# Four edits at the latents, the sample's value product and the place of the modulation tiles in a two-layer attention step

**Trace summary.** One profiled execution on the slowest core, in us unless ns is written; L12 is line 12 of the kernel. 1 busy time (PEld: TensorE's weight loads), 2 busy tenths in 40 slices (PEclk: granted clock), 3 DMA queues, 4 the chain that ended last, 5 costly groups with the idle time before them and its releaser, 6 DMA issues.

```text
span 1077.7 us, 19750 instructions
## 1 busy us (share of the span) xinstructions
PE 1048.5 (97%) x7628; PEld 911.2 (85%) x7628; DVE 709.9 (66%) x1530; ACT 480.0 (45%) x1080; POOL 356.2 (33%) x213
## 2 busy tenths in 40 slices
PE   8999999999999999999999999999999999999996
PEld 5787796878888888899999779687888888889995
DVE  2848997666889778465273899766688842326526
ACT  3535555343544434524453555534354444452431
POOL 1434635030123322434624463503012322243440
PEclk9999999999999999999999999999999999999998
DMA  9654122311114454314634112231111431121432
GB/s 358 234 153 143 60 78 69 94 40 40 41 60 161 153 176 157 117 60 148 226 112 146 50 57 82 69 93 40 40 40 59 161 97 57 60 79 60 151 134 83
DMA packets 36669, 114.20 MB, mean 106 GB/s; under 512 B 5592, under 2 KB 8248, under 8 KB 35680
## 3 DMA queue, kind: packets, MB, share of 16 engines
q1 hardware_dynamic: 35264, 110.43, 30.5%
q10 hardware_dynamic: 1312, 2.51, 0.6%
HBM read 105.80 MB, written 7.12 MB: 105 GB/s over the span
## 4 chain that ended last, share of the span: by engine, by line
PE 83%; DVE 9%; ACT 2%; POOL 2%; issue 1%; DMA 1%; SPq 1%; DVEq 0%; ACTq 0%
PE pj L776 19%; PE pj L778 18%; PE pj L777 18%; PE po L1112 4%; PE turned L1084 4%; PE ps L1057 3%; PE ps L1024 2%; PE pj L982 2%; PE pj L948 1%; PE pj L956 1%; DVE oa_s L1709 1%; PE ps L1033 1%; DMA bias_p<-in_wts 1%; DVE wide L1709 1%; PE pj L967 1%
## 5 line engine op out<-in xcount | busy, mean ns | idle before, releaser
L776 PE MATMUL pj<-h_hi,w_hi 128*128 128x272 f32 (+1 forms) x1528 | 455.8, 298 | 2.3 <-POOL w_lo L2020 2.0
L778 PE MATMUL pj<-h_lo,w_hi 128*128 128x272 f32 (+1 forms) x1528 | 446.6, 292 | 0.0
L777 PE MATMUL pj<-h_hi,w_lo 128*128 128x272 f32 (+1 forms) x1528 | 444.6, 291 | 0.0
L2020 POOL TENSOR_TENSOR w_lo<-ring,w_hi 128x1024 fp32r<-128x1024 f32 x99 | 247.4, 2499 | 485.6 <-ACT w_hi L1200 485.4
L776 PEld LDWEIGHTS pj<-h_hi,w_hi 128*128 128x128 f32 x1528 | 289.4, 189 | 13.7 <-issue 9.1
L777 PEld LDWEIGHTS pj<-h_hi,w_lo 128*128 128x128 f32 x1528 | 289.7, 190 | 0.6
L778 PEld LDWEIGHTS pj<-h_lo,w_hi 128*128 128x128 f32 x1528 | 288.9, 189 | 0.1
L1200 ACT ACTIVATE w_hi<-ring 128x1024 fp32r<-128x1024 f32 x99 | 105.1, 1061 | 76.5 <-PE pj L778 57.4
L1827 DVE CUSTOM_DVE_ANT_0 squares<-ring,silu_c 128x1024 f32<-128x1024 f32 x64 | 92.6, 1446 | 10.7 <-DMA ring<-in_wts 9.4
L1785 DVE TENSOR_SCALAR probs<-probs,inv 128x128 f32<-128x128 f32 (+4 forms) x136 | 81.5, 599 | 4.8
L2056 POOL TENSOR_TENSOR logit<-logit 128x272 f32<-128x272 f32 x32 | 30.1, 941 | 140.9 <-ACT logit L1287 140.9
(11 more groups left out here) (289 smaller groups left out, 1656.6 us busy)
## 6 DMA issues: line engine op xcount, KB each, us to landing
ring<-in_wts SPq DMA_DIRECT2D x150, 512.0 KB, 3.6
wide<-in_xT SPq DMA_DIRECT2D x4, 1088.0 KB, 7.4
wide<-in_wts SPq DMA_DIRECT2D x6, 512.0 KB, 15.4
ring<-in_wts SPq DMA_DIRECT2D x6, 384.0 KB, 3.1
x_between<-wide ACTq DMA_DIRECT2D x8, 272.0 KB, 2.0
wide<-x_between SPq DMA_DIRECT2D x2, 1088.0 KB, 5.6
bias_p<-in_wts SPq DMA_DIRECT2D x4, 512.0 KB, 13.2
bias_p<-bias_rows SPq DMA_DIRECT2D x1, 2048.0 KB, 8.1
```

What stands on the lines that cost most here:

```text
L776: pe.matmul(out, hi, h_hi[:, k, cols], start=(k == first), stop=False)
L777: pe.matmul(out, lo, h_hi[:, k, cols], start=False, stop=False)
L778: return pe.matmul(out, hi, h_lo[:, k, cols], start=False, stop=(k == stop))
L2020: pool.tensor_tensor(lo, w(splits[n]), hi.bitcast(F32), ALU.subtract).then_inc(s_wlo, 1)
```

**Timings so far.**

- median of three runs: 1081.99 us (1079.5 to 1084.49)
- profiled execution: 1079.5 us, of which the span is 1077.7 us
- PE busy: 1048.5 us (97%)
- DVE busy: 709.9 us (66%)
- ACT busy: 480.0 us (45%)
- POOL busy: 356.2 us (33%)
- mean granted TensorE clock: 0.990

**Reference program.**

```python
shift, scale, gate = split(silu(c) @ w_ada + b_ada, 3)
h = rmsnorm(x, g_norm) * (1 + scale) + shift
cq, ckv, kr, ga, qb, kb, vb, qi, ki, wi, gb, ma, mb = split(h @ w_in)
q = rmsnorm(cq, g_qnorm) @ w_uq                    # 8 heads, 64 + 32 rotary columns
k_nope, v = split(rmsnorm(ckv, g_kvnorm) @ w_ukv)  # the rotary key rope(kr) is shared by the heads
oa = softmax(q_nope k_nope + rope(q_rope) rope(kr)) v      # latent attention, causal by chunks of 64
score = sum_h wi[h] * relu(qi[h] ki)               # indexer; the top k keys of each query are kept
ob = softmax(qb kb * scale + bias, on those keys) vb       # sparse attention
m = sigmoid(ma) * ((oa * silu(ga)) @ w_oa) + sigmoid(mb) * ((ob * silu(gb)) @ w_ob)
x = x + gate * (m @ w_out)
```

**Patch.** Four edits. `ada_places`: the first four modulation tiles go to slots 14 to 17, one each, and from slot 18 on only every fourth slot takes two. `s_kr8`: the eight copies of the rotary key stand together behind the gates of the two `gb` tiles, with one count at their end. The sums of squares stand together behind all ten projections of the latents. The sample's value product is issued head by head, sixteen products of 32 columns in place of eight of 64.

```diff
@@ -156,7 +156,7 @@
 def ada_places(layer):
 
     first = attention_slots().index([("dp", 0, 0), ("dp", 4, 0)])
-    where = [first + d for d in range(2 * NH) for _ in range(1 + d % 2)]
+    where = list(range(first - 4, first)) + [first + d for d in range(2 * NH) for _ in range(2 if d % 4 == 1 else 1)]
     places = {}
     for n, j in zip(ada_tiles(layer), where):
         places.setdefault(j, []).append(n)
@@ -583,7 +583,7 @@
         per_layer = {
             s_par: 64, s_cache: 112, s_raw: 2, s_swp: 1, s_wtn: 1, s_vb: 2, s_vbf: 2, s_vtn: 2, s_gahi: 8, s_galo: 4, s_galo1: 4,
             s_gbhi: 8, s_gblo: 8, s_mhi: 16, s_mlo: 16, s_xsq: 16, s_xsum: 14, s_xst: 2, s_xrt: 2, s_iq: 4, s_kx: 2,
-            s_kxc: 1, s_kr8: NH, s_wi: 1, s_isc: 32, s_irl: 32, s_iac: 32, s_sel: 4, s_gin: 32, s_gad: 16, s_gat: 16, s_lat: 10,
+            s_kxc: 1, s_kr8: 1, s_wi: 1, s_isc: 32, s_irl: 32, s_iac: 32, s_sel: 4, s_gin: 32, s_gad: 16, s_gat: 16, s_lat: 10,
             s_lsq: 5, s_lst: 5, s_lrt: 2, s_lno: 2, s_ctc: 1, s_kv: 8, s_qn: 8, s_qrw: 4, s_qsw: 4, s_qr: 4, s_qap: 2, s_qac: 2,
             s_sco: NS, s_max: NS, s_exp: NS, s_pro: NS, s_ptt: NS, s_ptc: NS, s_pv: NS, s_oat: 1, s_oev: uses, s_qkb: 10,
             s_mth: 32, s_m: 16, s_xup: 16, s_gch: 3, s_kio: 16, s_xld[0]: 16, s_xld[1]: 16}
@@ -912,8 +912,13 @@
                     pe.wait_ge(s_irl, at(s_irl, len(isteps)))
                     pe.transpose(pt[0][0:TS, 0:P], raw_v[:, TP:NT], ident[:, :]).then_inc(s_vtn, 1)
 
-                    def sum_squares(n):
-
+                    for kind, n in (("ckv", 2), ("cq", 3)):
+                        for t in range(n):
+                            for b in range(2):
+                                project((kind, t, b))
+
+                    pe.wait_ge(s_irl, at(s_irl, len(isteps)))
+                    for n in range(5):
                         pe.wait_ge(s_lsq, at(s_lsq, n + 1))
                         for b in range(2):
                             out = ps[:, b, 0:HF] if n < 2 else pt[b][:, 0:HF]
@@ -921,22 +926,9 @@
                                              start=(n in (0, 2)), stop=(n in (1, 4)))
                         last.then_inc(s_lst, 1)
 
-                    for t in range(2):
-                        for b in range(2):
-                            project(("ckv", t, b))
-                    for t in range(3):
-                        for b in range(2):
-                            project(("cq", t, b))
-                            if t == 1 and b == 0:
-                                pe.wait_ge(s_irl, at(s_irl, len(isteps)))
-                            if t and not b:
-                                sum_squares(t - 1)
-                    sum_squares(2)
                     for t in range(EARLY_GB):
                         for b in range(2):
                             project(("gb", t, b))
-                            if t == 0:
-                                sum_squares(3 + b)
 
 
                     pe.wait_ge(s_lno, at(s_lno, 1))
@@ -1052,7 +1044,7 @@
                         elif kind == "mp":
                             if h == 0 and i == 0:
                                 pe.wait_ge(s_qr, at(s_qr, 4))
-                                pe.wait_ge(s_kr8, at(s_kr8, NH))
+                                pe.wait_ge(s_kr8, at(s_kr8, 1))
                                 pe.wait_ge(s_kv, at(s_kv, 8))
                             pe.matmul(out[:, 0:n], q_mla[0:96, h, P * i:P * i + P], k_mla[0:96, h, 0:n],
                                       start=True, stop=False)
@@ -1137,10 +1129,10 @@
                         pe.wait_ge(s_oev, at(s_oev, ends[last_ms] + 1))
                         loaded("uvs", 0)
                         wt = w((layer, "uvs", 0))[:, 0:1024].rearrange("p (c n) -> p c n", c=2)
-                        for t in range(NH // 2):
+                        for hh in range(NH):
                             for c in range(2):
-                                last = pe.matmul(po[:, 2 * TS * t:2 * TS * t + 2 * TS], wt[:, c, P * t:P * t + P],
-                                                 oa_s[:, c, 2 * TS * t:2 * TS * t + 2 * TS], start=(c == 0), stop=(c == 1))
+                                last = pe.matmul(po[:, TS * hh:TS * hh + TS], wt[:, c, P * (hh // 2):P * (hh // 2) + P],
+                                                 oa_s[:, c, TS * hh:TS * hh + TS], start=(c == 0), stop=(c == 1))
                         last.then_inc(s_oat, 1)
 
                     def output(job):
@@ -1351,8 +1343,6 @@
                         if n >= 3:
                             act.wait_ge(s_lst, at(s_lst, n - 2))
                         act.activation(squares[:, n % 3, :], dst, ACT.Square).then_inc(s_lsq, 1)
-                        for h in range(2 * n, min(2 * n + 2, NH)):
-                            act.activation(k_mla[64:96, h, :], kr[64:96, 0:TP], ACT.Copy).then_inc(s_kr8, 1)
                     act.wait_ge(s_lst, at(s_lst, 2))
                     act.activation(rstd[0].rearrange("p (b t) -> p b t", b=2), ps[:, :, 0:HF], ACT.Sqrt,
                                    bias=eps[:, :], scale=1.0 / KVL).then_inc(s_lrt, 1)
@@ -1365,6 +1355,10 @@
                         for b in range(2):
                             gate(("gb", t, b))
                         prepare()
+
+                    for h in range(NH):
+                        last = act.activation(k_mla[64:96, h, :], kr[64:96, 0:TP], ACT.Copy)
+                    last.then_inc(s_kr8, 1)
 
                     act.wait_ge(s_kio, at(s_kio, 16))
                     for t in range(4):
```

**Outcome.** The edit cost 2.9% of the run time.

The changed kernel takes **1111.41 us** (median of 4 runs, 1109.14 to 1112.08) against 1080.78 us for the kernel before on the same chip (4 runs, 1079.5 to 1084.49): a ratio of 1.029, 95% interval 1.025 to 1.032. It is slower by 30.6 us. Three more executions of it, the profiled one (1111.59 us) among them, took 1111.59 to 1116.41 us. The forecast was 1108 us with a range of 1092 to 1117.

The account below looks back on a forecast made before the run. TensorE was taken to bound the kernel. Per layer 2.5 + 1.8 + 7.9 + 1.7 = 13.9 us, two layers 27.8; on 1079.5 us that gives 1107.3, and with the runs' median 2.5 higher, 1082.0, the forecast was 1108, range 1092 to 1117.

Parts of the forecast that it names:

- The binding engine: Whole kernel: TensorE, busy 1048.5 of 1077.7 us, sets the time, so its new waits and instructions are paid in full.
- Latents: Sums and key copies: waits of 0.8 at the last sum and 2.5 at a uk bank, less 0.85: +2.5 us a layer.
- Sample's product: Sample's value product: narrowing doesn't shorten a record, so 32 records take 3.5 to 3.75 us: +1.8 us a layer.
- Tiles: Slots 14 to 17: moved modulation tiles make TensorE wait for exps, 0.5, 3.6, 0.6 and 3.1 us: +7.9 a layer.
- 3.8 without them: Slots 14 to 17: lower bound, us a layer, if the two meetings of tiles with GpSimd's work (4.1) are left out.
- rival 1: Slots 15 and 17: moved tiles and GpSimd's work don't meet; 8.2 us less, 1100 us; chance 0.20.
- Clock: TensorE's clock behind new long waits: one fall counted as met, +1.7 us a layer, bounds 0 and 5.1.
- The bound of 5.1: Upper bound, us a layer, for TensorE's clock: falls behind two waits and one behind the 32 short products.
- Hidden tiles: Slots 14 to 17: VectorE's list has room, leaving 2 x (2.5 + 1.8) = 8.6 us, 1090 us; chance 0.12.
- the faster kernel: Whole kernel: the 0.85 us wait at L948 goes in both layers, all else hidden or free, 1080 us; chance 0.03.
- no change: Whole kernel: sample's products alone don't change and the rest is small, 1082 us; chance 0.02.
- the clock falls behind every long wait: TensorE's clock falls there and behind the short products: 3.4 us more a layer, 1115 us; chance 0.10.

Follow-up runs that it names:

- the product twice: Kernel before, with each of the sample's eight 64-column value products issued twice into the same place (32 records); 1087.26 us against 1081.91, ratio 1.005.

**Why the prediction was right, and where not.**

**The binding engine** was named rightly: nothing in the change touched the amount of work of DVE, ACT or POOL, and every microsecond is a wait of PE, PE's own records, or PE's clock.

**Latents, forecast +2.5 a layer.** The wait at the last sum was 0.60 for 0.8, the bank's wait 2.40 for 2.5 (the forecast's own times, 181.9 less 179.5, give 2.4), the head wait of 0.85 is gone. The mechanism was right, and the pair of kernels for copies and sums shows why: the eight copies took 4.25 us for 4.6. Without clock the two waits less the old one are 2.15. The 3.1 and 3.7 in the table hold falls too: the one of 1.5 us in the index scores of layer 0, and 0.80 behind the bank's wait in layer 1, worth 1.6. Without them the stretches grew by 1.5 and 2.1 us, so the term was 1.0 and 0.4 too high.

**Sample's product, forecast +1.8.** 32 records took 3.65 us; +1.76. Right.

**Tiles, forecast +7.9.** The four waits were 0.36, 2.93, 0.33 and 2.71 for 0.5, 3.6, 0.6 and 3.1, and the start of slot 19 moved by 7.1 us against slot 15. Each was a little smaller, since DVE's list was rounded up at several places; both meetings with POOL took place (3.25 and 3.29 for 3.26). The bound "3.8 without them" was met by a kernel: with the tile ahead of the selection the layer grew by 3.6. The tile started 1.33 us ahead of POOL there, and rival 1 had put its deciding point at 1.3.

**Clock, forecast +1.7: the step that failed.** The sum took one fall a layer, behind one of the long waits. There were two or three: one of 3.2 us behind the 32 short records in both layers, one of 1.5 behind the last wait, and in layer 1 one of 1.6 behind the bank's wait. The term was 4.7 and 6.3 us. The bound of 5.1 counted the product, but at the price of a single fall; behind the 32-column records it was about double, and layer 1 lies above the bound. The working took the width only for the record's length, from a row that was itself followed by a fall: two facts side by side, from which the fall behind the new product could have been taken as the likely case.

The misses partly cancel: +3.0 and +4.6 for the clock, and +1.5 for the fall in the index scores; -1.0 and -0.4 for the latents; -0.8 a layer for the tiles; -1.8 once, before anything that was changed. Together 4.3, and the span grew by 4.3 us more than the sum of 27.8. That the measured time lies only 3.4 us above the forecast is therefore in part luck: the clock alone missed by 7.6.

**Rivals.** Hidden tiles, the faster kernel and no change fell. That the clock falls behind every long wait is half right: no fall behind the 2.93 us wait or behind the 2.40 of layer 0, a fall behind the 2.40 of layer 1 and behind the 2.71 of both layers. And it had the wrong bill, because a fall that is followed by a wait for DVE is no extra, as the forecast had it for its 3.6 us wait and the tiles alone show.

The rows decide here over what the forecast's rival took from a page: the Trainium skill, "TensorE: Matmul & The Clock Gate", section "What's actually happening", has the throttled state as the default that activity releases. A fall behind each long wait does not come out of these traces: the largest fall of the change stands behind a stretch in which PE shows no idle time (3.80 us busy of 3.80), and some waits of nearly 3 us pass without one.

**What to carry to other kernels.**

Splitting a small product into narrower ones costs its records and, in this kernel, nearly twice that again in clock: compare the granted clock of the stretch behind the nearest product of that width before pricing it. Work moved into slots where an engine has slack was free as long as a slot's list fitted the slot (two tiles here, not four), and the order inside a slot counts: tile before selection cost 4.9 us where selection before tile cost 14.2. Add waits and clock falls as alternatives, not as a sum, where a late engine follows; and don't chase a wait of 0.85 us when one untouched stretch varies by 1.6.

**What the runs showed of the hardware.**

**Width and the clock.** 32 records of 32 columns over 3.65 us were followed by a granted clock of 0.50 to 0.59 for some 7 us, in both layers of both kernels that have them; 32 records of 64 columns over 3.68 us at the same place by 1.00. The same holds for the other products of these kinds: the absorbed queries (L998), 32 records of 32 columns, have a fall behind them in both layers of all twelve traces, 1.7 or about 3.4 us lost (in the kernel that splits them in two, 5.1 in layer 0), and the 16 records of 64 columns of the unchanged value product have none in any of the nine traces that hold them.

**The place of a fall isn't fixed by the code.** The stretch from 211 to 217 us, untouched by most of the edits, had a clock of 0.72 or 0.73 in nine of the twelve traces, and of 0.54, 0.52 and 0.50 with the copies alone, the product alone and the product twice. Runs of one and the same kernel differ too: the kernel before took 1077.51 us at a mean clock of 0.991 in its fastest run and 1087.77 us at 0.979 in its slowest of 29 on one chip. So the falls vary without any edit. Each kernel has only one trace, so what part the shift of start times has in where they come is open.

**DVE and POOL.** A tile product took 1.23 us free, 3.25 to 3.29 when POOL's subtraction was already under way. The subtraction took 2.38 us when nothing of DVE's stood before its start (306.37), and 3.57 when a tile product ran from 0.12 us behind POOL's recorded start (322.33): 1.19 more, just about that product's 1.21. Then DVE's second product waited in turn, 2.06 more than alone, and ended 1.09 us after POOL (326.99 and 325.90); the one of slot 15 ended 1.08 after POOL (309.83 and 308.75). So the two take turns and neither merely slows: the Trainium skill, "SBUF — State Buffer", section "Who interferes with whom", has it so, and these rows agree.
